# Projection blocks and two lanes: the goal follows the lane further behind

### What is the reference?

```python
proj = h @ w_in
conv = sum(conv_w[j] * xp[:, j:j + L] for j in range(CONV_W))
qkv = silu(conv)
...
lmat = where(strict, einsum('bhncd,bhnsd->bhncs', kb, k) * decay, 0.0)
sol = triangular_solve(lmat + eye, rhs, lower=True)
def step(s, inp):
    v_new = ui - einsum('bhcd,bhde->bhce', wi, s)
    o = einsum('bhcd,bhde->bhce', qi * exp(gci), s) + einsum('bhcs,bhse->bhce', ai, v_new)
    s = s * exp(g_last) + einsum('bhcd,bhce->bhde', ki * exp(g_last - gci), v_new)
    return s, o
...
mix = concatenate([o_a, o_b], axis=-1) @ w_out
x = x + rmsnorm(mix)
ff = square(relu(rmsnorm(x) @ w_up)) @ w_down
x = x + rmsnorm(ff)
```

### What was edited?

`goal()` maps the lanes' progress to a number of blocks. Before, progress was the mean number of steps placed by the two lanes; now it is that of the lane with fewer. `half` is the step with which a lane begins chunk 8, `len(seq)` the number of steps of a lane. The goal is 48 at no progress, 96 at `half` and 196 at the end.

```diff
-GA, GB, GC = 48, 100, 0
+GA, GB, GC = 48, 100, 1
```

### Where does the old version spend its time?

How to read it: one execution, slowest core, us unless ns; L and a number is a source line. 1 busy time by engine, 2 the same in 40 slices (tenths; PEclk the granted TensorE clock), 3 DMA queues, 4 the chain that set the end, 5 groups by cost and what they waited for, 6 DMA issues and landing times.

```text
span 2096.4 us, 41970 instructions; the slowest of 8 cores (2066.3 to 2096.4 us)
## 1 busy us (share of the span) xinstructions
PE 1832.6 (87%) x14420; PEld 1235.7 (59%) x14420; DVE 1045.5 (50%) x2036; ACT 655.5 (31%) x1435; POOL 629.2 (30%) x686
## 2 busy tenths in 40 slices
PE   3857688889888898869896999999999999999984
PEld 2535456657555576636563666666666666666652
DVE  4748658875677666653143324141423233231467
ACT  2524356666455554435332210101010110101031
POOL 2525345555454765413314011111102020100012
PEclk9889789999999999879898999999999999999997
DMA  9386423333243433435577836354554555443646
GB/s 204 107 157 126 78 50 73 65 76 62 54 81 74 86 86 81 101 51 89 125 155 166 165 70 140 67 126 91 103 100 95 107 101 99 76 88 75 149 101 165
DMA packets 157386, 212.98 MB, mean 102 GB/s; under 512 B 50016, under 2 KB 141408, under 8 KB 141792
## 3 DMA queue, kind: packets, MB, share of 16 engines
q0 software_dynamic: 16160, 109.65, 30.5%
q1 hardware_dynamic: 141024, 100.65, 18.7%
HBM read 282.95 MB, written 38.27 MB: 153 GB/s over the span
## 4 chain that ended last, share of the span: by engine, by line
PE 68%; DVE 9%; DMA 8%; issue 6%; ACT 4%; POOL 3%; SPq 1%; DVEq 0%; ACTq 0%; POOLq 0%
PE pb L1176 43%; PE pb L1037 13%; DMA arena<-xr 3%; DMA sc_kT<-arena 2%; DVE arena L1323 2%; PE pb L1140 2%; DMA sc_vT<-arena 1%; DVE arena L1635 1%; PE pb L1138 1%; PE pb L1142 1%; DMA arena<-xp 1%; PE pb L1071 1%; POOL arena L2047 1%; DVE arena L1366 1%; PE pb L1016 1%
## 5 line engine op out<-in xcount | busy, mean ns | idle before, releaser
L1176 PE MATMUL pb<-hT,wbuf 128*128 128x347 bf16 (+1 forms) x3584 | 544.2, 314 | 6.0 <-DVE hT L1584 4.5
L1176 PE MATMUL pb<-arena,wbuf 128*128 128x347 bf16 (+1 forms) x3072 | 468.0, 313 | 0.0
L1176 PEld LDWEIGHTS pb<-hT,wbuf 128*128 128x128 bf16 x3584 | 353.6, 99 | 190.4 <-issue 6.9
L1176 PEld LDWEIGHTS pb<-arena,wbuf 128*128 128x128 bf16 x3072 | 300.2, 98 | 155.6
L1037 PE MATMUL pb<-arena,wbuf 128*128 128x350 bf16 (+5 forms) x1920 | 341.7, 320 | 27.4 <-DVE arena L1323 19.8
L1876 ACT ACTIVATE arena<-pb 128x347 bf16<-128x347 f32 (+1 forms) x192 | 88.1, 459 | 698.9 <-PE pb L1176 698.9
L1611 DVE TENSOR_TENSOR arena<-arena,pb 128x347 f32<-128x347 f32 (+1 forms) x336 | 172.3, 516 | 207.1 <-PE pb L1176 207.1
L1037 PEld LDWEIGHTS pb<-arena,wbuf 128*128 128x128 bf16 x1920 | 178.1, 100 | 120.1 <-issue 41.5
L1599 DVE TENSOR_TENSOR arena<-arena 128x347 bf16<-128x347 bf16 (+1 forms) x192 | 68.5, 363 | 354.2 <-ACT arena L1876 354.2
L1323 DVE SCALAR_TENSOR_TENSOR arena<-pb,pvh,arena 128x347 f32<-128x347 f32 (+3 forms) x288 | 164.1, 570 | 84.0 <-ACT arena L1738 67.6
L1037 PE MATMUL pb<-hT,wbuf 128*128 128x344 bf16 (+2 forms) x1024 | 173.0, 324 | 12.6 <-DVE arena L1323 10.9
(11 more groups left out here) (255 smaller groups left out, 2148.3 us busy)
## 6 DMA issues: line engine op xcount, KB each, us to landing
wbuf<-w_units POOLq DMA_DIRECT2D x72, 1024.0 KB, 9.7
wbuf<-w_dunits POOLq DMA_DIRECT2D x32, 1024.0 KB, 8.5
arena<-xp SPq DMA_DIRECT2D x8, 1024.0 KB, 12.9
arena<-xm SPq DMA_DIRECT2D x8, 1024.0 KB, 12.0
hT<-st_gdn SPq DMA_DIRECT2D x16, 512.0 KB, 4.5
arena<-st_gdn SPq DMA_DIRECT2D x16, 512.0 KB, 5.3
o_gdn_s<-arena SPq DMA_DIRECT2D x16, 512.0 KB, 3.6
arena<-xr SPq DMA_DIRECT2D x16, 347.0 KB, 8.8
```

The costliest lines, as they stand in the source:

```text
L1176: ins = e.matmul(out=pb[b["pb"]][:, 0:n], lhsT=wbuf[s["unit"] % 4][:, kc * cols + s["j"] * 128:kc * cols + (s["j"] + 1) * 128], rhs=src[:, ...
```

### How fast was the old version?

| what | value |
|---|---|
| time, median of 3 | 2082.34 us |
| profiled execution: its time, its span | 2097.98 us, 2096.4 us |
| TensorE busy | 1832.6 us (87%) |
| VectorE busy | 1045.5 us (50%) |
| ScalarE, GpSimd busy | 655.5 us (31%), 629.2 us (30%) |
| chain that ended last: TensorE, VectorE, DMA | 68%, 9%, 8% |
| conv, gate, u and o blocks (L1037) on TensorE | 341.7 + 173.0 us |
| output projection's rest and MLP (L1176) on TensorE | 544.2 + 468.0 us |
| spans of the eight cores | 2066.3 to 2096.4 us |

### What was expected?

TensorE was taken to bound the first 1,000 us, the only stretch changed, with only idle time to win. Sum: 2082.3 - 10.4 + 4.0 = 2076 us, range 2056 to 2098 us.

### What happened to the run time?

The edit hardly moved the run time (+0.47%).

The time went from 2082.11 to 2092.14 us (medians of four runs each, 2081.34 to 2084.49 and 2089.77 to 2095.23). The ratio is 1.0047, with a 95% interval of 1.0029 to 1.0065. In some executions the cores of one die ran several per cent longer at a lower granted clock; the ratios and medians here leave those out.

What follows compares the result with a forecast made beforehand.

Steps and rivals of the forecast that it cites:

- Lane steps go first, so lane 1 ends earlier, and a third of the last 31.3 us of idle time goes: Last three windows before 1,000 us: both lanes progress faster after the middle, blocks remain for the end; 10.4 us off.
- Blocks that open lane 1's second half come later, 1.5 blocks or 4 us: At lane 1's middle: blocks it waits for come later, at 2.69 us a block; 4 us added.
- strongest way to the other side: Lane 1 ends 13.5 us later with nothing left to cover it, 2096 us; slower by over 0.2% had chance 0.33.
- The mean goal is up to 50 blocks above the new one: While lane 1 waits at its middle, the mean goal rises with lane 0, up to 50 blocks above the new goal.
- Early in the lanes' first half the two goals hardly differ, so nothing was put down for it: Early first half of the lanes: both lie close together, so the goals hardly differ; no term in the sum.
- After 1,000 us everything is the same: The change acts only on the first 1,000 us; no difference after that, no term in the sum.

### Why was the prediction wrong: lane 1 stood at its gate?

The change lowers the number of blocks up to which projection blocks go ahead of lane steps, from one that follows the mean of the two lanes to one that follows the lane behind. It was forecast 0.3% faster, 2076 us, and came out 0.47% slower, 2092.14 us against 2082.11; the range (2056 to 2098 us) held it, but the sign was wrong.

**Main cause.** Lane 1 cannot pass the start of its chunk 9 until 149 blocks are placed, because a transpose there is multiplied by gate values that the last of those blocks make. While lane 1 is held, first at chunk 8 and then here, it is the lane behind, so the lowered goal stays under the number of blocks placed, and lane 0's steps, which no one waits for, go ahead of the blocks that would release lane 1. Lane 1 stood at the transpose for 30.0 us with the change and 17.1 us without it (means of eight cores). Counted from lane 0's first L1071, up to which both kernels have the same order, it arrived 5.3 us earlier, left 7.6 us later, and finished its last chunk 5.1 us later (808.4 against 803.3 us); the next stage, the output projection's rest (L1176), started 5.1 us later too. Lane 0 finished some 47 us earlier (566.9 against 614.3 us), which gained nothing. Two interventions on the changed kernel show the cause. With a ready block going ahead of lane 0's steps, but not of lane 1's, between 133 and 149 blocks, the wait fell to 17.5 us and the kernel took 1.0015 (0.9996 to 1.0033) of the time before instead of 1.0047 (1.0029 to 1.0065). With the transpose moved, in both lanes, from the start of chunk 9 to its end, so that the lane works on meanwhile and stands still there for about 7.3 us only, the kernel with the change took 0.9986 of the time before and the one without it, with the same move, 1.0031: the change's sign turned from 0.47% slower to 0.45% faster.

**Lane steps go first, so lane 1 ends earlier, and a third of the last 31.3 us of idle time goes: this step failed.** The 10.4 us of gain in the sum had no wait behind it that the change would shorten. The idle time of TensorE between 850 and 1000 us was 31.4 us after the change against 31.3 us before, each on its kernel's slowest core; in the last 150 us ahead of the next stage it fell by 2.5 us (33.9 to 31.4, means of eight cores). Lane 1 ended 5.1 us later and not earlier: the steps that went first were lane 0's. Less idle time was not less time either: from lane 0's first L1071 to the next stage TensorE was idle for 6.6 us less (123.7 against 130.3), and the stretch took 5.1 us more.

**Blocks that open lane 1's second half come later, 1.5 blocks or 4 us: the right mechanism, too small, and at another gate.** Block 146, the last gate block of lane 1, ended at 561.7 us on that scale instead of 552.4, 9.3 us later, or 3.5 blocks at the 2.69 us used in the sum. The prediction spoke of the start of lane 1's second half, chunk 8, and that came 9.3 us earlier with the change (lane 1's L1071 of that chunk at 492.9 against 502.2 us); the last block that it needs, 131, ended 4.8 us earlier (480.9 against 485.7). The delay arose at the second release, which the prediction does not mention. Its strongest way to the other side, that lane 0's priority holds back the blocks that lane 1 needs, by five blocks or 13.5 us, and the time is 2096 us, was the mechanism that came about, with 3.5 blocks, of which 5.1 us reached the end of lane 1.

**The mean goal is up to 50 blocks above the new one: too high.** By the order that `schedule` gives, the two goals lie at most 35 blocks apart in the kernel before. No term of the sum uses the figure.

**Early in the lanes' first half the two goals hardly differ, so nothing was put down for it: wrong.** The goals are close there, at most 4 blocks apart in the order of the kernel before, but the order differs from block 48 on. With the lower goal below 96 blocks alone, and the mean from there, the kernel took 0.9966 (0.9944 to 0.9988) of the time before. Lane 1's second half then began 10.9 us earlier (491.3 against 502.2 us). With the lower goal between 96 and 149 blocks alone it took 1.0078 (1.0058 to 1.0098), and from 96 blocks to the end 1.0008. So the change is a gain below 96 blocks and a larger loss above, and it is not the plain sum of parts tried alone: each part changes where the lanes stand for the next.

**After 1,000 us everything is the same: right.** From the start of the next stage to the end, the eight cores took 1089.8 us before and 1088.4 us after (means).

**How a different order of instructions becomes time.** TensorE's matmuls run in the order in which they were placed, so a quarter of a block that stands behind a lane step in the list also runs behind it: on the slowest core lane 1's wait holds 100 block matmuls after the change and 80 before. The Trainium skill says this of the engine ("PSUM — Partial Sum Buffer", section "Engine vs sequencer instructions": matmuls start and complete in program order); the traces of both kernels agree with it: on all eight cores the 3,328 matmuls of L1037, L1071, L1077, L1115 and L1119 ahead of the next stage start in the order in which `schedule` placed them.

Left open: the timed runs show 10 us, the two profiled executions 5.1 us between lane 0's first L1071 and the next stage, and a part may lie in what differs from execution to execution. The time to that first L1071, where both kernels have the same order, was 183.5 us in one and 179.1 us in the other. What share the granted clock has is open as well: in that stretch it was 0.937 on average before and 0.933 with the change, which in a stretch of this length is 50.9 and 54.8 us of full clock not granted (an estimate, (1 - clock) times length), and no run keeps the order and changes the clock. Why the moved transpose slowed the kernel without the change was not found either.

### What carries over to other kernels?

When a static order interleaves filler work with chains, ask for each chain which filler work releases it next, and let priority follow that. A rule that follows the chain furthest behind does the wrong thing when that chain is blocked on the filler itself: it then favours the chain that nobody waits for. Before taking idle time near the end of a stage as a gain, find which of the two, the chain or the filler, ends it, and by how much, with what each still has to do behind its last step (here 7.2 us behind the lane and 1.7 us behind the blocks). Here it was lane 1 by 8.0 us before the change and by 17.0 us with it, and with that lane sped up the filler took over.

### What was not expected?

- Two releases 16 blocks apart hold lane 1, and lane 1 stands at the second one for 17.1 us even before the change. That wait was not worth its length: with the transpose moved behind it, the kernel without the change was 0.31% slower. One transpose whose input is ready keeps the whole lane standing because the steps of a lane keep their order.
- On the slowest core the granted clock was 0.89 in the longer wait (0.92 over the eight cores), against 1.00 in the shorter one: TensorE was busy 26.51 of 30.76 us and 17.00 of 17.14 us. The stretch lost 4.3 us to idle time and ran part of the rest at the lower of the two levels.
- In one profiled execution, cores with the same instructions differ by 16 to 30 us in span (2072.2 to 2088.2 and 2066.3 to 2096.4 us), more than the effect. Counted from lane 0's first L1071 to the next stage, the cores of the kernel before spread over 12 us (804.1 to 816.3), those of the change over 9 us (810.9 to 820.3).
